# Third layer's attention: probabilities turned in 32 x 32 blocks by VectorE, attended products as 32-row tiles of TensorE

### What does this kernel compute?

```python
def block(args):                      # 128 queries at a time
    ...
    kg = jax.vmap(lambda kb, ib: kb[ib])(k, top_idx)
    vg = jax.vmap(lambda vb, ib: vb[ib])(v, top_idx)
    logits = jnp.einsum('bqhd,bqkd->bqhk', qb, kg).astype(jnp.float32) * (ATT_HEAD_DIM ** -0.5)
    logits = jnp.where(valid[:, :, None, :], logits, -jnp.inf)
    p = jax.nn.softmax(logits, axis=-1).astype(v.dtype)
    return jnp.einsum('bqhk,bqkd->bqhd', p, vg)
...
out = (o * jax.nn.silu(g)) @ odd_w_out[j]
```

### Which lines change?

VectorE turns each tile's probabilities itself, in 32x32 blocks, straight from SBUF to SBUF; TensorE's 256 transposes and the 64 copies from PSUM go. After a block turn, partition 32 i + r holds key 32 j + r (r below 32) for 32 queries of quarter i of each tile, so a product contracts over 32 partitions: for each of 16 blocks j of 32 keys, four matmuls of 32 rows, one for each quarter of TensorE's rows, write into four PSUM banks. The values are laid out four times on the partitions to match. Two heads (8 tiles, 256 columns) form a group: 16 runs of four matmuls, accumulated in banks 3 to 6, and one VectorE instruction multiplies a group's output with two gates. The runs of a group are spread, by the times that `attended_times` gives, between the logits of the next group's tiles and the products of the gates. The factor 0.5 moves into the values, and the separate negation of the maximum goes into the reduction. The logits have two PSUM banks (2 and 7).

```diff
@@ -39,6 +39,8 @@
 TWO_PI = (6.28125, 0.0019350051879882812, 3.019916050561733e-07)
 NRAW, NSPLIT = 4, 2
 LAG = 3
+KB = 32
+GROUP = 2 * TT
 FOX_LAG = 2
 HALVES = [(h, slice(h * RH, (h + 1) * RH)) for h in range(2)]
 HEADS = HALVES
...
@@ -179,7 +181,8 @@
         self.nc, self.t, self.ctx, self.debug, self.layers, self.names = nc, t, ctx, debug, layers, 0
         self.links_ = Links(nc, ctx)
         self.cols, n_cols = vector_columns()
-        self.banks = [ctx.enter_context(nc.psum_tensor(f"bank{i}", [P, T], F32))[:, :] for i in range(8)]
+        self.psum = ctx.enter_context(nc.psum_tensor("bank", [P, 8, T], F32))
+        self.banks = [self.psum[:, i, :] for i in range(8)]
         self.stat = self.banks[7]
         sb = self.sb
         self.vecs = sb("vecs", [P, n_cols])
...
@@ -316,10 +319,10 @@
         with ExitStack() as attn:
             sb = lambda name, shape: self.sb(name, shape, scope=attn)
             self.keys = sb("keys", [P, T])
-            self.values = sb("values", [P, TT, P])
+            self.values = sb("values", [P, T // KB, P])
             self.bias = sb("bias", [P, TT, T])
             self.probs = [sb(f"probs{i}", [P, T]) for i in range(LAG + 2)]
-            self.gate = [sb(f"gate{i}", [P, T]) for i in range(4)]
+            self.gates = sb("gate", [P, 4, T])
             self.small = sb("small", [P, 3 * AH * TT])
             with ExitStack() as index:
                 isb = lambda name, shape: self.sb(name, shape, scope=index)
...
@@ -327,7 +330,7 @@
                 self.score = isb("score", [P, TT, T])
                 self.ki, self.qi, self.wi = isb("ki", [P, T]), isb("qi", [P, IH // 2, T]), isb("wi", [P, TT, IH])
                 self.best = isb("best", [P, 2, 8])
-            self.probs_t = [sb(f"probs_t{i}", [P, TT, T]) for i in range(2)]
+            self.probs_t = [sb(f"probs_t{i}", [P, T // KB, 2 * TT, KB]) for i in range(2)]
         with ExitStack() as inner:
             self.odd_out = self.out_buffers(AH, inner)
...
@@ -2170,6 +2173,35 @@
     return gate_times(AH - 1)[-1] + 0.3 + 0.5 * i
 
 
+def og_made(i):
+
+    return ("made", "og", i // 2)
+
+
+def gate_buffer(k, g):
+
+    slot = g // 2 % 4
+    pair = k.gates[:, 2 * slot:2 * slot + 2, :] if slot < 2 else k.tables[:, 2 * slot - 4:2 * slot - 2, :]
+    return pair[:, g % 2, :]
+
+
+def gate_pair(k, n):
+
+    slot = n % 4
+    return k.gates[:, 2 * slot:2 * slot + 2, :] if slot < 2 else k.tables[:, 2 * slot - 4:2 * slot - 2, :]
+
+
+def attended_times(n):
+
+    start, step = (GROUP * (n + 1) + 1.9, 1.6) if n + 1 < AH // 2 else (GROUP * (n + 1) + 2.0, 1.0)
+    return [start + step * j / TT for j in range(T // KB)]
+
+
+def by_quarter(ap):
+
+    return ap.rearrange("p h t -> p (h t)").rearrange("p (a i q) -> p i a q", i=P // KB, q=KB)
+
+
 def og_source(k):
     return lambda i: k.Q[:, i, :]
...
@@ -2263,55 +2291,60 @@
             if key[0] == "ki":
                 yield from block(key, [("activated", "swapped", key), ("made", "plain", key), ("activated", "wi")], at)
             elif key[0] == "v":
-                yield from block(key, [("activated", "v")], at)
+                yield from block(key, [("activated", "v", TT - 1)], at)
             elif key[0] == "g":
                 yield from block(key, [("made", "gate", key[1])], at)
             else:
                 yield from rotated(key, at)
 
     def turn_values():
-        yield V_TURN
-        bank, free = k.work.take(("activated", "values"))
-        k.bank["v_t"] = bank
-        for j in range(TT):
-            for w in need(*free, ("activated", "v")):
-                e.wait_ge(*w)
-            m = e.transpose(bank[:, j * P:(j + 1) * P], k.gate[3][:, j * P:(j + 1) * P], k.ident[:, :])
-        m.then_inc(*did("multiplied", "v_t"))
+        for b in range(TT):
+            yield V_TURN + 0.5 * b
+            bank, free = k.work.take(("activated", "values", b))
+            k.bank["v_t", b] = bank
+            for j in range(TT):
+                for w in need(*free, ("activated", "v", b)):
+                    e.wait_ge(*w)
+                m = e.transpose(bank[:, j * P:(j + 1) * P], k.gates[:, b, j * P:(j + 1) * P], k.ident[:, :])
+            m.then_inc(*did("multiplied", "v_t", b))
 
     merge(main(), index_weights(), turn_values(), scores())
     k.end("tensor", "index")
+    free_now = [until for b in k.banks[3:7] for until in k.work.withdraw(b)]
+    k.work.give(k.stat, ("activated", "root", "odd"))
 
     def front(i):
         head, t = divmod(i, TT)
-        bank, free = k.work.take(("made", "reduced_odd", i))
+        bank, free = k.work.take(("made", "max_odd", i))
         k.bank["logits", i] = bank
         for w in need(*free, ("pooled", "turned", ("q", head)), ("pooled", "turned", ("k", 0))):
             e.wait_ge(*w)
         e.matmul(bank[:, :], k.Q[:, head, t * P:(t + 1) * P], k.keys[:, :], start=True, stop=True,
                  skip_group_check=True).then_inc(*did("multiplied", "logits", i))
 
-    def back(i):
-        turn_tensor(k, e, need, did, "odd", i, TT, k.probs[i % (LAG + 2)])
-
-    def finish(head):
-        bank, free = k.work.take(("made", "og", head))
-        k.bank["attended", head] = bank
-        for j in range(TT):
-            for w in need(*free, ("activated", "values"), *turned(head * TT + TT - 1), *turned(head * TT + TT - 2)):
+    def attended(n):
+        for j, at in enumerate(attended_times(n)):
+            yield at
+            for w in need(*([("made", "og", n - 1)] if n else free_now), ("activated", "values", TT - 1),
+                          ("made", "turned_odd", GROUP * (n + 1) - 1)):
                 e.wait_ge(*w)
-            m = e.matmul(bank[:, :], k.values[:, j, :], k.probs_t[head % 2][:, j, :], start=j == 0, stop=j == TT - 1,
-                         skip_group_check=True)
-        m.then_inc(*did("multiplied", "attended", head))
-
-    turned = lambda i: [turn_done("odd", i)]
+            for i in range(P // KB):
+                rows = slice(i * KB, (i + 1) * KB)
+                m = e.matmul(k.banks[3 + i][:, 0:GROUP * KB], k.values[rows, j, :],
+                             k.probs_t[n % 2][rows, j, :, :].rearrange("p a q -> p (a q)"), start=j == 0,
+                             stop=j == T // KB - 1, skip_group_check=True)
+        m.then_inc(*did("multiplied", "attended", n))
+
     def out_blocks():
         for cb in range(2):
-            at = AH * TT + 0.5 + 4 * cb
-            yield from out_block(k, e, need, did, "odd", "odd_out", k.odd_out[0], cb, 0, [at + (i + 0.5) / 4 for i in range(DT)])
-
-    merge(in_tiles(AH * TT, (0, front), (LAG, back), (LAG + 1, at_head_end(finish))),
+            at = AH * TT + 0.1 + 6 * cb
+            yield from out_block(k, e, need, did, "odd", "odd_out", k.odd_out[0], cb, 0, [at + (i + 0.5) / 4.5 for i in range(DT)])
+
+    merge(in_tiles(AH * TT, (0, front)), chain(*(attended(n) for n in range(AH // 2))),
           chain(*(block(("g", g), [("made", "gate", g)], gate_times(g)) for g in range(3, AH)), out_blocks()))
+    for b in k.banks[3:7]:
+        k.work.give(b, ("made", "og", AH // 2 - 1))
+    k.stat_until = k.work.withdraw(k.stat)
     k.end("tensor", "odd")
     out_tensor(k, e, need, did, "odd", "odd_out", *k.odd_out, "lru", both=True, done=2)
     k.end("tensor", "odd_out")
...
@@ -2331,21 +2364,12 @@
     m.then_inc(*did("multiplied", "turn_" + s, i))
 
 
-def turned_copy(k, s, i, width, probs_t):
-    t = i % TT
-    return (probs_t[:, 0:width, t * P:(t + 1) * P],
-            k.bank.get(("turn_" + s, i), k.banks[0])[:, 0:width * P].rearrange("p (j q) -> p j q", q=P))
-
-
 def softmax_vector(k, e, need, did, s, i, logits, bias, prob, small, scale, *ready):
 
-    mx = small[:, 3 * i:3 * i + 1]
+    least = small[:, 3 * i:3 * i + 1]
     for w in need(*ready):
         e.wait_ge(*w)
-    e.tensor_tensor_reduce(prob, logits, bias, 1.0, 3 * NEG, ALU.add, ALU.max, mx).then_inc(*did("made", "reduced_" + s, i))
-    for w in need(("made", "reduced_" + s, i)):
-        e.wait_ge(*w)
-    e.tensor_scalar(mx, mx, -scale, None, ALU.mult).then_inc(*did("made", "max_" + s, i))
+    e.tensor_tensor_reduce(prob, logits, bias, -scale, -3 * NEG, ALU.add, ALU.min, least).then_inc(*did("made", "max_" + s, i))
 
 
 def divide_vector(k, e, need, did, s, i, prob, small):
...
@@ -2358,11 +2382,11 @@
     e.tensor_scalar(prob, prob, inv, None, ALU.mult).then_inc(*did("made", "probs_" + s, i))
 
 
-def exp_scalar(k, e, need, did, s, i, prob, small, scale):
+def exp_scalar(k, e, need, did, s, i, prob, small):
     mx, total = (small[:, 3 * i + j:3 * i + j + 1] for j in (0, 1))
     for w in need(("made", "max_" + s, i)):
         e.wait_ge(*w)
-    e.activation(prob, prob, ACT.Exp, bias=mx, scale=scale, accum_out=total).then_inc(*did("activated", "exp_" + s, i))
+    e.activation(prob, prob, ACT.Exp, bias=mx, scale=-1.0, accum_out=total).then_inc(*did("activated", "exp_" + s, i))
 
 
 def odd_vector(k, e):
...
@@ -2454,30 +2478,29 @@
         t = i % TT
```

(82 more changed lines are left out.)

### What did one profiled run look like?

How to read it: one execution, slowest core, us unless ns; L and a number is a source line. 1 busy time by engine, 2 the same in 40 slices (tenths; PEclk the granted TensorE clock), 3 DMA queues, 4 the chain that set the end, 5 groups by cost and what they waited for, 6 DMA issues and landing times.

```text
span 1793.2 us, 32966 instructions
## 1 busy us (share of the span) xinstructions
PE 1713.0 (96%) x13216; PEld 1283.9 (72%) x13216; DVE 1255.7 (70%) x2295; ACT 807.6 (45%) x1498; POOL 803.0 (45%) x710
## 2 busy tenths in 40 slices
PE   5999999999999899999999999999999999999997
PEld 5677777777776678767766666688777777777666
DVE  7599999999999687369975655533888527255553
ACT  3444444534533363364434444434676534344443
POOL 3544344344433245377851111444555545544433
PEclk9999999999999999899999999999999999999999
DMA  7212222221222133212221111032322232443312
GB/s 300 94 64 79 98 74 71 96 83 63 95 96 84 37 121 120 71 64 78 83 83 36 36 36 36 31 100 78 110 72 85 71 103 73 139 128 111 112 53 91
DMA packets 51879, 154.75 MB, mean 86 GB/s; under 512 B 5888, under 2 KB 12032, under 8 KB 51600
## 3 DMA queue, kind: packets, MB, share of 16 engines
q1 hardware_dynamic: 51728, 152.65, 25.2%
HBM read 150.50 MB, written 2.13 MB: 85 GB/s over the span
## 4 chain that ended last, share of the span: by engine, by line
PE 66%; DVE 15%; issue 8%; ACT 4%; POOL 3%; DMA 0%; DVEq 0%; POOLq 0%; ACTq 0%; SPq 0%
PE bank L518 15%; PE bank L522 14%; PE bank L519 14%; PE bank L1266 7%; PE bank L2303 3%; PE bank L2291 3%; PE bank L2330 2%; DVE best L2417 2%; DVE score L2420 2%; DVE ya L1575 2%; POOL w_lo L492 2%; DVE lru_xc L2776 2%; PE bank L3001 1%; PE bank L1224 1%; PE bank L3016 1%
## 5 line engine op out<-in xcount | busy, mean ns | idle before, releaser
L492 POOL TENSOR_TENSOR w_lo<-raw,w_hi 128x512 fp32r<-128x512 f32 (+2 forms) x434 | 581.3, 1355 | 690.1 <-ACT w_hi L474 690.0
L518 PE MATMUL bank<-h_hi,w_hi 128*128 128x512 f32 x1368 | 586.4, 429 | 12.4 <-DVE attn_tmp L2395 4.0
L522 PE MATMUL bank<-h_lo,w_hi 128*128 128x512 f32 x1368 | 541.6, 396 | 5.7 <-DVE h_lo L939 4.4
L519 PE MATMUL bank<-h_hi,w_lo 128*128 128x512 f32 x1368 | 540.5, 395 | 0.0
L474 ACT ACTIVATE w_hi<-raw 128x512 fp32r<-128x512 f32 (+2 forms) x434 | 247.4, 603 | 246.9 <-PE bank L522 163.6
L518 PEld LDWEIGHTS bank<-h_hi,w_hi 128*128 128x128 f32 x1368 | 260.7, 191 | 101.0 <-issue 43.1
L522 PEld LDWEIGHTS bank<-h_lo,w_hi 128*128 128x128 f32 x1368 | 259.9, 190 | 69.5 <-DVE h_lo L939 9.2
L519 PEld LDWEIGHTS bank<-h_hi,w_lo 128*128 128x128 f32 x1368 | 261.3, 191 | 59.8 <-issue 13.7
L1575 DVE SCALAR_TENSOR_TENSOR ya<-padded,vecs,ya 128x512 f32<-128x512 f32 x240 | 216.6, 902 | 3.9
L2365 ACT ACTIVATE probs<-probs,small 128x512 f32<-128x512 f32 x64 | 46.3, 723 | 106.9 <-DVE small L2348 106.8
L3077 DVE CUSTOM_DVE_ANT_0 fox_probs<-bank,fox_keybias 128x128 f32<-128x128 f32 (+3 forms) x64 | 28.8, 488 | 84.7 <-PE bank L3001 84.4
(11 more groups left out here) (389 smaller groups left out, 2802.0 us busy)
## 6 DMA issues: line engine op xcount, KB each, us to landing
raw<-even_in SPq DMA_DIRECT2D x57, 512.0 KB, 3.7
raw<-odd_in SPq DMA_DIRECT2D x39, 512.0 KB, 3.4
raw<-ada SPq DMA_DIRECT2D x32, 512.0 KB, 3.9
raw<-fox_in SPq DMA_DIRECT2D x25, 512.0 KB, 3.6
raw<-lru_in SPq DMA_DIRECT2D x24, 512.0 KB, 3.5
ada_first<-ada SPq DMA_DIRECT2D x16, 512.0 KB, 14.0
raw<-even_out SPq DMA_DIRECT2D x16, 512.0 KB, 3.5
raw<-odd_out SPq DMA_DIRECT2D x16, 512.0 KB, 3.4
```

The lines of the kernel that those rows point to most:

```text
L492: e.tensor_tensor(k.w_lo[s % NSPLIT][:, at], k.raw[n % NRAW][:, at], k.w_hi[s % NSPLIT][:, at].bitcast(F32), ALU.subtract).then_inc(*did(" ...
L518: e.matmul(out, hi[:, w], x[i][0], start=start and i == 0, stop=False, skip_group_check=True)
L519: e.matmul(out, lo[:, w], x[i][0], start=False, stop=False, skip_group_check=True)
L522: m = e.matmul(out, hi[:, w], x[i][1], start=False, stop=stop and i == kt - 1, skip_group_check=True)
```

### How fast was the old version?

| | us |
|---|---|
| median of 3 runs | 1792.17 (1792.06 to 1792.57) |
| span of the profiled execution | 1793.2 |
| TensorE (PE) busy, share of the span | 1713.0 (96%) |
| VectorE (DVE) busy | 1255.7 (70%) |
| ScalarE (ACT) busy | 807.6 (45%) |
| GpSimd (POOL) busy | 803.0 (45%) |

### What was expected?

TensorE was taken to bound the attention: +38 us for changes of shape, +1 for turning the values, -22 for the turns, sum +17, taken as +15 for fewer waits, giving 1807 us, between 1780 and 1830.

### What happened to the run time?

Change in run time: +0.67%.

| | us |
|---|---|
| before, median | 1792.37 (1792.06 to 1794.21, 4 runs) |
| after, median | 1804.85 (1803.95 to 1807.68, 4 runs) |
| ratio after to before | 1.0067, 95% interval 1.0053 to 1.0081 |

The kernel became slower by 12.5 us.

A forecast was written before the change was run, and what follows sets the result against it.

The forecast's parts named there:

- TensorE bounds the attention, VectorE has room: In the attention, TensorE is busy 213.94 of 217.00 us and VectorE 128.16, so TensorE's own sequence counts.
- The streamed columns stay, since four 32-row products go side by side: Attended products: 128 runs of 256 columns on each quarter take about 58 us, as the 128 passes before.
- A change of shape costs about 0.35 us: Each run between full-height products costs TensorE 0.35 us beside streaming; 110 x 0.35 = 38 us.
- About 110 of the 128 runs stand alone: In the attention's schedule, about 110 of 128 runs stand alone and pay 0.35 us each, 38 us.
- The turns give back 22 us, and a few waits about 2: TensorE loses 64 turns of 0.35 us, 22.4 us, and a few waits for turned probabilities; +17 becomes +15.
- Turning the values four times costs 1 us: Turning the values four times instead of once adds 12 transposes, about 1 us.
- The other side: the change of shape is mostly hidden, 1780 us: In the attention, each run costs only 0.1 us, 11 us in all; the turns' 22 us win; faster given 0.26.

### Why was the prediction right?

The forecast was slower, 1807 us within 1780 to 1830; 1804.85 us was measured, 12.5 us above the kernel before. The main cause is the change of shape of TensorE: the runs of four 32-row products stand in 94 rows between products of full height, and each row costs about 0.42 us beside its streaming, 94 x 0.42 = 39 us. This was shown by taking it away. With one product of full height in the place of each four 32-row products, same columns, same schedule, same work of VectorE (a kernel that no longer keeps the four quarters apart), the time was 1766.47 us, 38.4 us less than the changed one; in the attention itself 36.7 us went beside TensorE's waits. With the 32-row products kept and only gathered, four runs at a time, it was 1774.05 us.

- *TensorE bounds the attention, VectorE has room.* Right. VectorE took over the turns at 0.71 us a tile and its busy time in the attention rose from 128.16 to 149.76 us. Still, the kernel before with only the turn moved to VectorE (without the second half of the turn, so its attended values are not those of the attention) took 1761.98 us against 1792.36, 30.4 us less.
- *The streamed columns stay, since four 32-row products go side by side.* Right. With the sixteen runs of a group in one row, each further run costs 0.43 us, and one product of full height with the same 256 columns costs 0.43 us as well (0.89 us between its neighbours, less two steps of 0.23). The Trainium skill, in TensorEngine Tiling (Array Packing), Theoretical Speedup, gives up to 4x for a small dimension of at most 32, and the trace agrees: the four products of a run together take what one of full height takes, 0.43 us.
- *A change of shape costs about 0.35 us.* Right in mechanism, a little low: 0.42 us for one run between two projection products (1.31 us apart instead of 0.46, less 0.43 of streaming). The forecast took it from two 64-row products in another part of the kernel, 1.25 us less 0.9 of streaming; at 0.43 us a pass, as measured since, the same pair gives 0.39. The Trainium skill, TensorEngine Tiling (Array Packing), Key Properties, says that changing the tiling mode drains TensorE, and gives no price; the 0.42 us is what this trace shows for going out and back. The trace also shows that weights are not loaded ahead across the change, and which of the two takes the time stays open.
- *About 110 of the 128 runs stand alone.* 76 do; the other 52 stand in 18 rows of two, three or sixteen, so 94 rows pay. Price and count erred in opposite directions, 39 us instead of 38, which is luck.
- *The turns give back 22 us, and a few waits about 2.* This is the term that was sized worst. Removing the turns alone gave 30.4 us. The forecast counted from the turn's start to the next product's start, 0.35 us, and that start comes before the turn has streamed to its end. From the logits in front of a turn to the second product behind it, it is 1.54 us with the turn and 1.09 without: a turn costs 0.45 us, 29 us in all. With 30.4 us in this term the forecast would have been near 1801 us.
- *Turning the values four times costs 1 us.* Not seen apart. In the changed kernel the logits begin 1.3 us later than before (932.6 against 931.3 us), in three kernels that share this part they begin at 929.7 to 930.3 us, earlier than before; 1 us is within the scatter of that stage.
- *The other side: the change of shape is mostly hidden, 1780 us.* It is not hidden where a row stands alone. A time of about 1775 us came only when the runs were gathered and most changes did not take place.

By these runs the 12.5 us are -30.4 us for the turns, +38.4 us for the changes of shape, and +4.5 us for the rest, which is the difference between full-height products in the new schedule (1766.47) and in the old one (1761.98). The three terms are differences between four measured times, so they add up by construction and prove nothing further. The rest is known to a few us only, since the four times of the kernel with full-height products in the new schedule spread from 1763.86 to 1771.05. In the profiled executions the attention took 194.0 us in the new schedule and 190.9 in the old one, and TensorE waited 3.2 us there against 1.2; most of the 3.2 us, 2.5, is for a group's output, since the next group needs the same four banks. The rest was not taken apart further. The forecast had only the 1 us for the values in its place, and took turns and waits 6 us too low. That it came within 2.2 us of the measured time is in part luck, because these two errors cancel in part; that the kernel becomes slower follows from the change of shape and the turns without it (+38.4 - 30.4 = +8 us).

### What carries over to other kernels?

When products are packed into tiles of fewer rows, count the rows of such products between products of full height, not the products: each row here cost 0.42 us beside its streaming. Gather them until the engine that feeds them begins to be late: 16 runs as one row, and as four rows of four, took nearly the same time (1775.6 and 1774.1 us), because the single row gave in waits (7.6 us against 1.1) what it saved in changes. To price an instruction that is to go, measure in the trace to the second product behind it, and against the same pair of lines where it does not stand between.

### What did the hardware show that was not expected?

Four 128x128 transposes hold TensorE for 0.45 us, though the product behind them starts 0.35 us after them: the missing part appears in the next step, 0.32 us instead of 0.23. Loading weights for eight 32-row passes, four times as many loads as for full height, cost nothing visible inside a row: 0.43 us a run in both shapes. At the edge of a row the loads are not ahead: the first load of a run starts with the run, where in the lines shown the load for a product of full height starts 0.23 us ahead of it.
